# Expert weights' low parts made for whole slabs, and the scatter as two fp32r products with a matrix of zeros and ones

## The chip, the cores and the metric

The kernel runs on one core of one Trainium2 chip. The metric is the device time of one execution in microseconds; lower is better. Times are medians of several runs. The profile shows one execution, with its own time.

## What is computed

Two transformer blocks of two layers each run one after the other over 256 rows of 1024 columns, in float32. The change concerns one part of the second layer of the first block, a mixture of experts: each row goes to 2 of 8 experts, and their results are added with the gates as weights.

```python
def moe_swiglu(x, router_w, router_b, w1, w3, w2):
    logits = (x @ router_w + router_b).astype(jnp.float32)
    top_v, top_i = lax.top_k(logits, TOP_K)
    top_p = jax.nn.softmax(top_v, axis=-1)
    gate = jnp.sum(jax.nn.one_hot(top_i, N_EXPERTS, dtype=jnp.float32) * top_p[..., None], axis=-2)
    out = jnp.zeros_like(x)
    for e in range(N_EXPERTS):
        out = out + gate[..., e:e + 1] * swiglu(x, w1[e], w3[e], w2[e])
    return out
```

An expert has three matrices, 1024 x 2816 twice and 2816 x 1024, 34.6 MB in all.

## The kernel before

**Two parts.** Products of the experts are made with operands split in two: a high part, which is the value rounded to fp32r, and a low part, which is the value minus the high part. One product of full numbers becomes three: high x high, high x low, low x high. ScalarE (ACT) makes the high parts, VectorE (DVE) the low ones, TensorE (PE) the products.

**Items, chunks, slabs.** The router (`moe_route`) finds for each expert which rows it has. One item is one expert with up to 128 rows; here there are eight items. The item loop is written out per engine in `moe_experts`, with a hardware loop (`Fori`) over items, and semaphores between the engines. An item has 11 chunks (`CH` = 11, `LAST` = 10) of 256 hidden columns. A chunk has three slabs of 128 x 2048 (1 MB): `UP_A` and `UP_B`, which hold the two halves (over the 1024 input columns) of both up matrices for this chunk, and `W2`. In the text they are A, B and W2. SyncE (SP) loads them into a ring of nine slots, three chunks deep, and loads a slot anew when its slab's low part is made (`low[k]`). The high and low parts have one buffer per slab kind, so the high part of chunk c+1 follows TensorE's use of chunk c (`used[k]`, counted in halves).

**TensorE's order** in an item: for each chunk c, `up` with A (12 products of 512 columns), `turn` of the hidden values of chunk c-1 (two transposes), `up` with B (12), `down` of chunk c-1 with W2 (12, into banks 0 and 1, which add up over the item). After `down` in chunk 1 comes `scatter` of the item before. After chunk 6 the `weighed` matrix is transposed into bank 7. At the end it turns the last chunk, gathers the next item's rows (`gather`) and does the last `down`.

**Scatter.** `weighed` holds, for each row of the output and each slot of the item, the gate or zero; transposed it is `backT`. `scatter` multiplies it with the item's result `y` in four products of 512 columns in plain fp32, into banks 5, 6, 7 and 5 again. The fourth waits until VectorE has added the first to the output `h` (`added`). The first `down` of an item waits for `y_out`, which frees banks 0 and 1.

**ACT's order** at the start of an item: high part of chunk 0's A in two halves with the two halves of x between them, B's halves, y, W2's halves; then in each chunk the halves of the next chunk's A and B, with `turned` (hidden high part) and the silu between them, and this chunk's W2. **VectorE's order** follows it, one low part behind each high part: at the start A half 0, x low half 0, A half 1, x low half 1, B, W2; then per chunk c: A half 0 of c+1, hidden low part of c-1, A half 1, B half 0, the product of the silu (`hidden`), B half 1, W2 of c in two halves; in chunk 1 then the four additions (`add`). An engine does its instructions in this order; a wait holds up all behind it.

Of the kernel before, what the change touches and what calls it, by code (L numbers as in the profile page):

```python
# [38 lines left out]
P = 128  # L39
# [2014 lines left out]
class MoeSignals:  # L2054
# [3 lines left out]
    def __init__(self, nc, ctx):  # L2058
        sig = lambda name, step=1: Signal(nc, ctx, name, step)
        self.slab = [sig(f"expert_slab{s}", 16) for s in range(SLOTS)]  # L2060
        self.placed, self.weighed, self.gathered = sig("placed"), sig("weighed"), sig("gathered")
        self.x_high, self.x_low = sig("x_high"), sig("x_low")
        self.high = [sig(f"expert_high{k}") for k in range(3)]
        self.low = [sig(f"expert_low{k}") for k in range(3)]
        self.used = [sig(f"expert_used{k}") for k in range(3)]
        self.silu, self.hid, self.turned = sig("moe_silu"), sig("moe_hidden"), sig("moe_turned")
        self.hid_high, self.hid_low = sig("moe_hid_high"), sig("moe_hid_low")
        self.y_out, self.scattered, self.added = sig("y_out"), sig("scattered"), sig("added")
        self.back_turned, self.back_out = sig("back_turned"), sig("back_out")
# [5 lines left out]
def moe_stage(K, T, layer):  # L2075

    nc, arg = K.nc, K.arg  # L2080
    ctx = ExitStack()
    with ctx:
        rows = K.tmp(ctx, "hn_rows", [P, NBLK, DM])

        def first_loads(sp):
            for c in range(3):
                for k, w in enumerate(("moe_w1", "moe_w3", "moe_w2")):
                    sp.dma_start(K.ring_buf[:, 3 * c + k, :], arg[w][c]).then_inc(K.moe.slab[3 * c + k].sem, 16)

# [3 lines left out]
        place, backT = K.tmp(ctx, "place", [P, NBLK, P]), K.tmp(ctx, "backT", [P, NBLK, P])  # L2093
# [9 lines left out]
        moe_route(K, T, layer, rows, slot_of, gate_of, table, place, backT, gather, first_loads)  # L2103
        moe_experts(K, slot_of, gate_of, table, place, backT, gather)


def moe_route(K, T, layer, rows, slot_of, gate_of, table, place, backT, gather, first_loads):
# [4 lines left out]
    with ctx:  # L2112
# [18 lines left out]
        with nc.Block() as block:  # L2131
# [44 lines left out]
            def _(v):  # L2176
# [7 lines left out]
                nc.vector.memset(backT[:, :, :], 0.0).then_inc(M.back_out.sem, 1)  # L2184
# [69 lines left out]
def moe_experts(K, slot_of, gate_of, table, place, backT, gather):  # L2254
# [13 lines left out]
    with ctx:  # L2268
# [6 lines left out]
        y = sb("expert_y", [P, DM])  # L2275
# [6 lines left out]
        with nc.Block() as block:  # L2282
            @block.sync
            def _(sp):
# [7 lines left out]
                with sp.Fori(0, items - 1) as i:  # L2292
                    e = sp.value_load(table[0:1, bass.ds(i, 1)], min_val=0, max_val=NE - 1)
                    for c in range(3, CH):
                        loads(e, c, i * 2 * CH + 2 * (CH + c - 2))
                    following = sp.value_load(table[0:1, bass.ds(i + 1, 1)], min_val=0, max_val=NE - 1)
                    for c in range(3):

                        loads(following, c, i * 2 * CH + 2 * (CH + [9, 10, 8][c] + 1))
                e = sp.value_load(table[0:1, bass.ds(items - 1, 1)], min_val=0, max_val=NE - 1)  # L2300
                for c in range(3, CH):
                    loads(e, c, items * 2 * CH + 2 * (c - 2))
                ple_proj = W.next + DM // 256
                for c in range(CH - 3, CH):
                    for k in range(3):
                        sp.wait_ge(low[k].sem, items * 2 * CH + 2 * (c + 1))
# [7 lines left out]
            def _(t):  # L2314
                for k in range(3):
                    t.sem_inc(used[k].sem, 2)
                    t.sem_inc(low[k].sem, 2 * CH)
                items = t.value_load(count_at, min_val=NE, max_val=MAX_ITEMS)

                def up(c, k, i):  # L2320

                    out = K.bank[2 + c % 2][:, :]
                    for half in range(2):
                        t.wait_ge(low[k].sem, i * 2 * CH + (2 * (CH + c) + half + 1))
# [14 lines left out]
                def down(c, i):  # L2339
                    t.wait_ge(M.hid_low.sem, i * CH + (c + 1))  # L2340
                    if c == 0:
                        t.wait_ge(M.y_out.sem, i + 1)
                    for j in range(2):
                        t.wait_ge(low[W2].sem, i * 2 * CH + (2 * (CH + c) + j + 1))
# [7 lines left out]
                def scatter(i):  # L2352

                    t.wait_ge(M.y_out.sem, i + 1)
                    t.wait_ge(M.back_out.sem, i + 1)
                    for n in range(4):
                        blk, half = divmod(n, 2)
                        if n == 3:
                            t.wait_ge(M.added.sem, i * 4 + 1)
                        nc.tensor.matmul(K.bank[ADD_BANKS[n]][:, :], backT[:, blk, :], y[:, half * 512:(half + 1) * 512],  # L2360
                                         start=True, stop=True).then_inc(M.scattered.sem, 1)
# [29 lines left out]
            def _(a):  # L2391
# [17 lines left out]
                with a.Fori(0, items) as i:  # L2409
# [6 lines left out]
                    nc.scalar.activation(y[:, :], K.psum[:, 0:DM], ACT.Copy).then_inc(M.y_out.sem, 1)  # L2416
                    for half in range(2):
                        hi(0, W2, half, i)
                    for c in range(CH):
# [14 lines left out]
                        if c == 6:  # L2434

                            a.wait_ge(M.back_turned.sem, i + 1)
                            nc.scalar.activation(backT[:, :, :], BACK[:, 0:2 * P].rearrange("p (b t) -> p b t", t=P),
                                                 ACT.Copy).then_inc(M.back_out.sem, 1)
                    turned(LAST, i)
                a.wait_ge(used[W2].sem, items * 2 * CH + 2)  # L2440
                nc.scalar.activation(y[:, :], K.psum[:, 0:DM], ACT.Copy).then_inc(M.y_out.sem, 1)
# [6 lines left out]
            def _(v):  # L2448
                def lo(c, k, half, i):
                    v.wait_ge(high[k].sem, i * 2 * CH + (2 * c + half + 1))  # L2450
                    nc.vector.tensor_tensor(part(1, k, half), raw(c, k, half), as_f(part(0, k, half)),  # L2451
# [24 lines left out]

                def add(i):
# [37 lines left out]


# [1011 lines left out]
```

## Time and profile before

| what | us |
|---|---|
| median of three runs | 2838.97 |
| lowest, highest | 2838.4, 2840.15 |
| the profiled execution, its own time | 2844.49 |
| its span, from the first to the last instruction | 2842.7 |
| TensorE busy in the span | 2750.7 |
| VectorE busy | 1997.5 |
| ScalarE busy | 1576.8 |

The expert stage takes some 820 us of the span, from about 655 to 1477 us. Engines in the rows: PE is TensorE's products, PEld its weight loads (they overlap products), DVE VectorE, ACT ScalarE, SP SyncE. A line such as L2451 is the line of the kernel; where a helper records an operation, all its calls have one line. Products are pipelined, and their ends in the trace are modelled, so the time that one takes in a row is read from start to start. "x5" behind an operation counts instructions that were put together in one row. A product of plain fp32 stands in the trace as two records.

### The profile page before, as it was taken

Reading aid. Unit: us, or ns where it says so; the run is one execution under the profiler, and the core shown is the slowest. Engines: PE = TensorE matmul, PEld = TensorE weight load, DVE = VectorE, ACT = ScalarE, POOL = GpSimd, SP = SyncE. Lnnn points to the kernel's source line nnn. Section 1 sums busy time; section 2 is a strip of 40 time slices with the busy share of each in tenths; the row PEclk is TensorE's granted clock in tenths of the full one; section 3 lists DMA queues with packets and bytes.
Section 4 is the critical chain, followed back from the end, with each engine's and each line's share of the span. In section 5 each row is a group of like instructions: output and inputs, shape, how many; then the busy total and the mean of one; then the engine's idle time right before and its main releaser. Section 6 shows DMA issues by size and latency. Waiting matters only on the chain. (4 is left out here: it accounts for less than half of the span.)

```text
span 2842.7 us, 48932 instructions
## 1 busy us (share of the span) xinstructions
PE 2750.7 (97%) x19312; PEld 2405.0 (85%) x19312; DVE 1997.5 (70%) x2948; ACT 1576.8 (55%) x2445; POOL 21.6 (1%) x22
## 2 busy tenths in 40 slices
PE   8999999999999999999999999999999999999998
PEld 7849998847787787787778999988998999988898
DVE  7566556568898889889876656675656656676655
ACT  6255445256777777777765435554534434555533
POOL 0100000100000000000000000000000000000000
PEclk9999999999999999999999999999999999999999
DMA  6425533208889889889874556334554556245450
GB/s 261 137 114 205 198 135 121 77 2 350 341 321 369 339 317 377 326 336 363 332 288 171 185 190 179 143 119 171 182 201 153 205 182 201 89 159 196 162 200 35
DMA packets 102358, 599.41 MB, mean 211 GB/s; under 512 B 23212, under 2 KB 28844, under 8 KB 33080
## 3 DMA queue, kind: packets, MB, share of 16 engines
q1 hardware_dynamic: 102200, 597.18, 56.6%
q8 instruction: 114, 1.87, 0.3%
q14 instruction: 44, 0.36, 0.0%
HBM read 594.24 MB, written 6.12 MB: 211 GB/s over the span
## 5 line engine op out<-in xcount | busy, mean ns | idle before, releaser
L2451 DVE TENSOR_TENSOR expert_w_low<-weight_ring,expert_w_high 128x1024 fp32r<-128x1024 f32 x528 | 630.7, 1223 | 62.7 <-ACT expert_w_high L2397 51.8
L2397 ACT ACTIVATE expert_w_high<-weight_ring 128x1024 fp32r<-128x1024 f32 x528 | 555.2, 1059 | 102.8 <-PE psum L2329 55.3
L745 PE MATMUL psum<-hnT_parts,weight_high 128*128 128x256 f32 x3360 | 430.0, 281 | 0.0
L745 PEld LDWEIGHTS psum<-hnT_parts,weight_high 128*128 128x128 f32 x3360 | 417.0, 189 | 7.8
L797 DVE TENSOR_TENSOR weight_low<-weight_ring,weight_high 128x1024 fp32r<-128x1024 f32 x330 | 385.0, 1218 | 11.7 <-ACT weight_high L791 11.7
L791 ACT ACTIVATE weight_high<-weight_ring 128x1024 fp32r<-128x1024 f32 x330 | 334.8, 1053 | 13.1 <-PE psum L762 9.5
L810 ACT ACTIVATE gate_act<-gate_sum 128x256 f32<-128x256 f32 x110 | 46.0, 418 | 497.3 <-DVE gate_sum L857 497.3
L2329 PE MATMUL psum<-expert_w_high,expert_x_high 128*128 128x512 f32 x704 | 288.8, 410 | 2.2 <-DVE expert_x_low L2470 2.0
L2909 PE MATMUL psum<-hnT_parts,slab_high 128*128 128x256 f32 x1440 | 277.1, 288 | 0.0
L2329 PE MATMUL psum<-expert_w_high,expert_x_low 128*128 128x512 f32 x704 | 276.4, 393 | 0.0
L2329 PE MATMUL psum<-expert_w_low,expert_x_high 128*128 128x512 f32 x704 | 274.7, 390 | 0.0
L857 DVE TENSOR_TENSOR gate_sum<-psum,root_rows 128x256 f32<-128x256 f32 x110 | 46.6, 424 | 278.1 <-PE psum L745 272.5
L2909 PEld LDWEIGHTS psum<-hnT_parts,slab_high 128*128 128x128 f32 x1440 | 229.0, 191 | 4.5 <-issue 4.5
L745 PE MATMUL psum<-hnT_parts,weight_low 128*128 128x256 f32 x1680 | 231.8, 281 | 0.0
L745 PEld LDWEIGHTS psum<-hnT_parts,weight_low 128*128 128x128 f32 x1680 | 213.0, 189 | 0.0
L3134 DVE TENSOR_TENSOR slab_low<-weight_ring,slab_high 128x1024 fp32r<-128x1024 f32 x144 | 170.8, 1221 | 53.4 <-ACT slab_high L3012 52.2
L2909 PE MATMUL psum<-hnT_parts,slab_low 128*128 128x256 f32 x720 | 203.8, 283 | 0.0
L2329 PEld LDWEIGHTS psum<-expert_w_high,expert_x_high 128*128 128x128 f32 x704 | 132.6, 188 | 32.8 <-DVE expert_w_low L2451 5.3
L3012 ACT ACTIVATE slab_high<-weight_ring 128x1024 fp32r<-128x1024 f32 (+1 forms) x152 | 149.9, 1027 | 15.7 <-PE psum L2909 10.3
L2329 PEld LDWEIGHTS psum<-expert_w_high,expert_x_low 128*128 128x128 f32 x704 | 132.4, 188 | 29.8
L2329 PEld LDWEIGHTS psum<-expert_w_low,expert_x_high 128*128 128x128 f32 x704 | 133.1, 189 | 26.6 <-issue 1.9
L762 PE MATMUL psum<-weight_high,hid_hi 128*128 128x512 f32 x440 | 137.5, 390 | 3.7 <-issue 3.7
(416 smaller groups left out, 4732.6 us busy)
## 6 DMA issues: line engine op xcount, KB each, us to landing
weight_ring<-in_moe_w SPq DMA_DIRECT2D x264, 1024.0 KB, 7.0
weight_ring<-in_w_in SPq DMA_DIRECT2D x52, 1024.0 KB, 5.8
weight_ring<-in_ffn_w_gate SPq DMA_DIRECT2D x44, 1024.0 KB, 4.9
weight_ring<-in_ffn_w_up SPq DMA_DIRECT2D x44, 1024.0 KB, 6.9
weight_ring<-in_ffn_w_down SPq DMA_DIRECT2D x44, 1024.0 KB, 4.9
weight_ring<-in_ffn_w SPq DMA_DIRECT2D x33, 1024.0 KB, 5.0
weight_ring<-in_w_gate SPq DMA_DIRECT2D x24, 1024.0 KB, 4.9
weight_ring<-in_w_branch SPq DMA_DIRECT2D x24, 512.0 KB, 3.5
```

The lines of the kernel that those rows point to most:

```text
L745: last = nc.tensor.matmul(sums(t, k), w[:, kt, :], x[:, kt, :], start=(m == 0 and kt == 0), stop=(m == 2 and kt == KT - 1))
L762: last = nc.tensor.matmul(K.bank[2 * blk + half][:, :], x[:, t % 3, blk * P:(blk + 1) * P], w[:, half * 512:(half + 1) * 512], start=opens ...
L791: nc.scalar.activation(hi, raw, ACT.Copy).then_inc(split_hi.sem, 1)
L797: nc.vector.tensor_tensor(lo, raw, as_f(hi), ALU.subtract).then_inc(split_lo.sem, 1)
L810: nc.scalar.activation(gate[:, t % 3, :], gate_sum[:, t % 3, :], ACT.Silu).then_inc(silu.sem, 1)
L857: nc.vector.tensor_tensor(gate_sum[:, at, :], sums(t, 0), root_rows[:, :], ALU.mult).then_inc(K.gate_summed.sem, 1)
L2329: last = nc.tensor.matmul(out, x_parts[x][:, kt, :], w[:, j, :], start=(kt == 0 and m == 0), stop=(kt == KT - 1 and m == 2))
L2397: nc.scalar.activation(part(0, k, half), raw(c, k, half), ACT.Copy).then_inc(high[k].sem, 1)
L2451: nc.vector.tensor_tensor(part(1, k, half), raw(c, k, half), as_f(part(0, k, half)), ALU.subtract).then_inc(low[k].sem, 1)
L2909: last = mm(out, w[c][:, half * P:(half + 1) * P], x[a][:, kt, :], start=start, stop=stop)
L3012: copy = lambda out, src: nc.scalar.activation(out, src, ACT.Copy)
L3134: nc.vector.tensor_tensor(low_piece(q), raw_piece(q), as_f(high_piece(q)), ALU.subtract).then_inc(K.split_lo.sem, 1)
```

## The change

1. VectorE's `lo` makes the low part of a whole slab (2048 columns) in place of two halves. It waits for both halves' high part. `low[k]` counts slabs and no longer halves, so TensorE's `up` and `down` and SP's loads wait for whole slabs. In VectorE's order the pairs become single operations: at an item's start x low half 0, A, x low half 1, B, low part of y, W2; per chunk the hidden low part of c-1, A of c+1, the hidden product, B of c+1, W2 of c.
2. `backT` holds zeros and ones, in fp32r. VectorE makes it (`turned_back`, in chunk 7) from the transposed matrix by a comparison with zero, and beside it each slot's gate (`slot_gate`) by a sum over the rows. ACT's copy of `backT` in chunk 6 is gone.
3. ACT scales y by `slot_gate` as it leaves PSUM and writes its high part; VectorE makes its low part (`low_y`) from the same banks. The first `down` of an item and the scatter wait for `y_low`.
4. `scatter` makes two fp32r products, with the high and the low part of y, for each of the four.

```diff
                 def up(c, k, i):
 
                     out = K.bank[2 + c % 2][:, :]
+                    t.wait_ge(low[k].sem, i * CH + (CH + c + 1))
                     for half in range(2):
-                        t.wait_ge(low[k].sem, i * 2 * CH + (2 * (CH + c) + half + 1))
...
                 def down(c, i):
                     t.wait_ge(M.hid_low.sem, i * CH + (c + 1))
                     if c == 0:
-                        t.wait_ge(M.y_out.sem, i + 1)
+                        t.wait_ge(M.y_low.sem, i + 1)
+                    t.wait_ge(low[W2].sem, i * CH + (CH + c + 1))
                     for j in range(2):
-                        t.wait_ge(low[W2].sem, i * 2 * CH + (2 * (CH + c) + j + 1))
...
                     t.wait_ge(M.back_out.sem, i + 1)
                     for n in range(4):
                         blk, half = divmod(n, 2)
                         if n == 3:
                             t.wait_ge(M.added.sem, i * 4 + 1)
-                        nc.tensor.matmul(K.bank[ADD_BANKS[n]][:, :], backT[:, blk, :], y[:, half * 512:(half + 1) * 512],
-                                         start=True, stop=True).then_inc(M.scattered.sem, 1)
...
+                        cols = slice(half * 512, (half + 1) * 512)
+                        nc.tensor.matmul(K.bank[ADD_BANKS[n]][:, :], backT[:, blk, :], y_high[:, cols], start=True, stop=False)
+                        nc.tensor.matmul(K.bank[ADD_BANKS[n]][:, :], backT[:, blk, :], y_low[:, cols],
+                                         start=False, stop=True).then_inc(M.scattered.sem, 1)
...
-                    nc.scalar.activation(y[:, :], K.psum[:, 0:DM], ACT.Copy).then_inc(M.y_out.sem, 1)
+                    nc.scalar.activation(y_high[:, :], K.psum[:, 0:DM], ACT.Copy, scale=slot_gate[:, 0:1]).then_inc(M.y_out.sem, 1)
...
-                        if c == 6:
-
-                            a.wait_ge(M.back_turned.sem, i + 1)
-                            nc.scalar.activation(backT[:, :, :], BACK[:, 0:2 * P].rearrange("p (b t) -> p b t", t=P),
-                                                 ACT.Copy).then_inc(M.back_out.sem, 1)
...
-                def lo(c, k, half, i):
-                    v.wait_ge(high[k].sem, i * 2 * CH + (2 * c + half + 1))
-                    nc.vector.tensor_tensor(part(1, k, half), raw(c, k, half), as_f(part(0, k, half)),
+                def lo(c, k, i):
+                    v.wait_ge(high[k].sem, i * 2 * CH + (2 * c + 2))
+                    nc.vector.tensor_tensor(w_parts[1][:, k, :], K.ring_buf[:, slot(c, k), :], as_f(w_parts[0][:, k, :]),
                                             ALU.subtract).then_inc(low[k].sem, 1)
...
+                def turned_back(i):
+                    v.wait_ge(M.back_turned.sem, i + 1)
+                    nc.vector.tensor_reduce(slot_gate[:, :], BACK[:, 0:2 * P], AX.X, ALU.add)
+                    nc.vector.tensor_scalar(backT[:, :, :], BACK[:, 0:2 * P].rearrange("p (b t) -> p b t", t=P), 0.0, None,
+                                            ALU.is_gt).then_inc(M.back_out.sem, 1)
+
+                def low_y(i):
+                    v.wait_ge(M.back_out.sem, i + 1)
+                    v.wait_ge(M.y_out.sem, i + 1)
+                    nc.vector.scalar_tensor_tensor(y_low[:, :], K.psum[:, 0:DM], slot_gate[:, 0:1], as_f(y_high[:, :]),
+                                                   ALU.mult, ALU.subtract).then_inc(M.y_low.sem, 1)
...
-                    for half in range(2):
-                        lo(0, UP_A, half, i)
-                        x_low(half, i)
-                    for k in (UP_B, W2):
-                        for half in range(2):
-                            lo(0, k, half, i)
+                    x_low(0, i)
+                    lo(0, UP_A, i)
+                    x_low(1, i)
+                    lo(0, UP_B, i)
+                    low_y(i)
+                    lo(0, W2, i)
                     for c in range(CH):
-                        if c < LAST:
-                            lo(c + 1, UP_A, 0, i)
                         if c:
                             turned(c - 1, i)
                         if c < LAST:
-                            lo(c + 1, UP_A, 1, i)
-                            lo(c + 1, UP_B, 0, i)
+                            lo(c + 1, UP_A, i)
                         v.wait_ge(M.silu.sem, i * CH + (c + 1))
                         nc.vector.tensor_tensor(hidden[:, :], gate[:, c % 2, :], K.bank[2 + c % 2][:, 256:512],
                                                 ALU.mult).then_inc(M.hid.sem, 1)
                         if c < LAST:
-                            lo(c + 1, UP_B, 1, i)
+                            lo(c + 1, UP_B, i)
                         if c:
-                            for half in range(2):
-                                lo(c, W2, half, i)
+                            lo(c, W2, i)
                         if c == 1:
                             add(i)
                         if c == 4:
                             weigh(i)
                             put_in_place(i + 1)
+                        if c == 7:
+                            turned_back(i)
                     turned(LAST, i)
+                low_y(items)
                 add(items)
```

Left out: the new semaphore and tiles, the counts in SP's waits (halved, the same slabs), and the zeroing of `slot_gate` and `backT` in the router.

## Rows read from the trace of the kernel before

**Rows 1.** The page: the span and the instructions in it

```profile
span 2842.7 us, 48932 instructions
```

**Rows 2.** Windows, one item: length, busy us (instructions) per engine, granted clock, DMA

```profile
965.96:1067.19 101.23, 100.68 (x462) 81.27 (x461) 90.25 (x99) 77.58 (x92) 0.00 (x0) 1.00 0.87 341
```

**Rows 3.** Costliest groups: line, engine, operation, shapes, count | busy, mean ns | idle before

```profile
L2451 DVE TENSOR_TENSOR expert_w_low<-weight_ring,expert_w_high 128x1024 fp32r<-128x1024 f32 x528 | 630.7, 1223 | 62.7 <-ACT expert_w_high L2397 51.8
```

**Rows 4.** Waits, 654 to 1482 us: us in total, times, longest

```profile
PEld psum L2360 <- DVE h L2482: 10.7, 8, 1.4
...
PEld psum L2329 <- DVE expert_w_low L2451: 5.3, 8, 2.2
```

**Rows 5.** Timeline of an item's start: start us, us, engine, line, operation [idle before]

```profile
959.39 2.53 DVE L2451 TENSOR_TENSOR expert_w_low<-weight_ring,expert_w_high 128x1024 fp32r<-128x1024 f32 x2 [1.67 <-ACT expert_w_high L2397]
959.60 1.06 ACT L2397 ACTIVATE expert_w_high<-weight_ring 128x1024 fp32r<-128x1024 f32 x1 [0.24 <-PE psum L2347]
...
961.83 0.42 DVE L2474 TENSOR_TENSOR expert_hid_low<-psum,expert_hid_high 128x256 fp32r<-128x256 f32 x1
...
965.03 0.68 DVE L2470 TENSOR_TENSOR expert_x_low<-psum,expert_x_high 128x512 fp32r<-128x512 f32 x1
...
965.96 0.48 PE L2329 MATMUL psum<-expert_w_high,expert_x_high 128*128 128x512 f32 x1
...
966.16 1.03 ACT L2416 ACTIVATE expert_y<-psum 128x1024 f32<-128x1024 f32 x1 [0.28 <-PE psum L2347]
966.28 0.39 PE L2329 MATMUL psum<-expert_w_low,expert_x_high 128*128 128x512 f32 x1
...
968.16 5.76 DVE L2451 TENSOR_TENSOR expert_w_low<-weight_ring,expert_w_high 128x1024 fp32r<-128x1024 f32 x5 [0.18 <-ACT expert_w_high L2397]
...
971.30 0.39 PE L2329 MATMUL psum<-expert_w_high,expert_x_low 128*128 128x512 f32 x1
971.71 0.19 PEld L2329 LDWEIGHTS psum<-expert_w_high,expert_x_high 128*128 128x128 f32 x1 [0.45 <-DVE expert_w_low L2451]
```

**Rows 6.** Timeline of the same item's scatter

```profile
979.38 3.49 DVE L2451 TENSOR_TENSOR expert_w_low<-weight_ring,expert_w_high 128x1024 fp32r<-128x1024 f32 x3
...
980.26 2.73 PE L2360 MATMUL psum<-expert_y,backT 128*128 128x512 f32 x6
...
982.79 2.58 DVE L2482 TENSOR_TENSOR h<-h,psum 128x512 f32<-128x512 f32 x4
...
983.52 1.13 PE L2360 MATMUL psum<-expert_y,backT 128*128 128x512 f32 x2 [0.52 <-DVE h L2482]
```

**Rows 7.** Groups by shape on VectorE: count | busy us, mean ns | idle before

```profile
L560 DVE TENSOR_TENSOR slab_low<-weight_ring,slab_high 128x2048 fp32r<-128x2048 f32 x3 | 6.9, 2292 | 5.7 <-ACT slab_high L552 5.7
...
L477 DVE SCALAR_TENSOR_TENSOR hnT_parts<-psum,cols,hnT_parts 128x256 fp32r<-128x256 f32 x88 | 39.4, 480 | 24.5 <-ACT hnT_parts L472 24.1
...
L1957 DVE TENSOR_REDUCE negmax<-logit 128x2 f32<-128x256 f32 x16 | 6.7, 420 | 0.5
```

**Rows 8.** The page, DMA issues: count, KB each, us to landing

```profile
weight_ring<-in_moe_w SPq DMA_DIRECT2D x264, 1024.0 KB, 7.0
```

**Rows 9.** Timeline of TensorE: three products after idle stretches

```profile
119.03 0.39 PE L1394 MATMUL psum<-zb,AkT 64*64 64x64 f32 x6 [3.04 <-issue]
...
2370.66 0.60 PE L464 MATMUL psum<-norm_diag,h 128*128 128x128 f32 x3 [2.90 <-DVE norm_diag L452]
...
2582.76 0.44 PE L2933 MATMUL psum<-shape_consts,prob 128*128 128x128 f32 x2 [2.36 <-DVE prob L3185]
```

**Rows 10.** Windows of TensorE alone: length, busy us (products), granted clock, DMA

```profile
119.60:123.01 3.41, 3.41 (x30) 0.50 0.02 5
...
2370.70:2376.00 5.30, 5.15 (x42) 1.00 0.96 248
2584.02:2587.43 3.41, 3.41 (x20) 0.50 0.75 252
```

**Rows 11.** Windows of all engines: 36 products in the first and a later item

```profile
661.05:670.95 9.90, 9.90 (x37) 7.97 (x38) 9.38 (x10) 8.82 (x10) 0.00 (x0) 0.83 1.02 424
965.96:974.57 8.61, 8.58 (x37) 6.73 (x37) 8.43 (x9) 8.05 (x9) 0.00 (x0) 1.00 1.01 426
```

More of the change, by code:

```diff
@@ L2068, in __init__ @@
         self.y_out, self.scattered, self.added = sig("y_out"), sig("scattered"), sig("added")
+        self.y_low = sig("y_low")
         self.back_turned, self.back_out = sig("back_turned"), sig("back_out")
@@ L2092, in moe_stage @@
         table = K.tmp(ctx, "item_table", [1, 32], I32)
-        place, backT = K.tmp(ctx, "place", [P, NBLK, P]), K.tmp(ctx, "backT", [P, NBLK, P])
+        place, backT = K.tmp(ctx, "place", [P, NBLK, P]), K.tmp(ctx, "backT", [P, NBLK, P], F32R)
+        slot_gate = K.tmp(ctx, "slot_gate", [P, 1])
         def gather(kts):
@@ L2101, in gather, with moe_route @@
                     last.then_inc(K.moe.gathered.sem, 1)
-        moe_route(K, T, layer, rows, slot_of, gate_of, table, place, backT, gather, first_loads)
-        moe_experts(K, slot_of, gate_of, table, place, backT, gather)
-def moe_route(K, T, layer, rows, slot_of, gate_of, table, place, backT, gather, first_loads):
+        moe_route(K, T, layer, rows, slot_of, gate_of, table, place, backT, slot_gate, gather, first_loads)
+        moe_experts(K, slot_of, gate_of, table, place, backT, slot_gate, gather)
+def moe_route(K, T, layer, rows, slot_of, gate_of, table, place, backT, slot_gate, gather, first_loads):
     nc, M = K.nc, K.moe
@@ L2183, in _ @@
                 nc.vector.memset(counts[:, 3, :], 1.0)
-                nc.vector.memset(backT[:, :, :], 0.0).then_inc(M.back_out.sem, 1)
+                nc.vector.memset(slot_gate[:, :], 0.0)
+                nc.vector.memset(as_f(backT[:, :, :]), 0.0).then_inc(M.back_out.sem, 1)
                 v.wait_ge(*act("root"))
@@ L2251, in moe_route, with moe_experts @@
     K.bias_in.advance(1)
-def moe_experts(K, slot_of, gate_of, table, place, backT, gather):
+def moe_experts(K, slot_of, gate_of, table, place, backT, slot_gate, gather):
     nc, arg, W, M = K.nc, K.arg, K.weights, K.moe
@@ L2274, in moe_experts @@
         hid_parts = [sb(n, [P, 256], F32R) for n in ("expert_hid_high", "expert_hid_low")]
-        y = sb("expert_y", [P, DM])
+        y_high, y_low = (sb(n, [P, DM], F32R) for n in ("expert_y_high", "expert_y_low"))
         count_at = table[0:1, 2 * MAX_ITEMS:2 * MAX_ITEMS + 1]
@@ L2294, in _ @@
                     for c in range(3, CH):
-                        loads(e, c, i * 2 * CH + 2 * (CH + c - 2))
+                        loads(e, c, i * CH + (CH + c - 2))
                     following = sp.value_load(table[0:1, bass.ds(i + 1, 1)], min_val=0, max_val=NE - 1)
                     for c in range(3):
-                        loads(following, c, i * 2 * CH + 2 * (CH + [9, 10, 8][c] + 1))
+                        loads(following, c, i * CH + (CH + [9, 10, 8][c] + 1))
                 e = sp.value_load(table[0:1, bass.ds(items - 1, 1)], min_val=0, max_val=NE - 1)
                 for c in range(3, CH):
-                    loads(e, c, items * 2 * CH + 2 * (c - 2))
+                    loads(e, c, items * CH + (c - 2))
                 ple_proj = W.next + DM // 256
@@ L2305, in _ @@
                     for k in range(3):
-                        sp.wait_ge(low[k].sem, items * 2 * CH + 2 * (c + 1))
+                        sp.wait_ge(low[k].sem, items * CH + (c + 1))
                     freed = [n for n in range(W.next, W.next + SLOTS) if n % SLOTS // 3 == c % 3]
@@ L2316, in _ @@
                     t.sem_inc(used[k].sem, 2)
-                    t.sem_inc(low[k].sem, 2 * CH)
+                    t.sem_inc(low[k].sem, CH)
                 items = t.value_load(count_at, min_val=NE, max_val=MAX_ITEMS)
@@ L2352, in scatter @@
                 def scatter(i):
-                    t.wait_ge(M.y_out.sem, i + 1)
+                    t.wait_ge(M.y_low.sem, i + 1)
                     t.wait_ge(M.back_out.sem, i + 1)
@@ L2433, in _ @@
                                 hi(c, W2, half, i)
-                        if c == 6:
-                            a.wait_ge(M.back_turned.sem, i + 1)
-                            nc.scalar.activation(backT[:, :, :], BACK[:, 0:2 * P].rearrange("p (b t) -> p b t", t=P),
-                                                 ACT.Copy).then_inc(M.back_out.sem, 1)
                     turned(LAST, i)
                 a.wait_ge(used[W2].sem, items * 2 * CH + 2)
-                nc.scalar.activation(y[:, :], K.psum[:, 0:DM], ACT.Copy).then_inc(M.y_out.sem, 1)
+                nc.scalar.activation(y_high[:, :], K.psum[:, 0:DM], ACT.Copy, scale=slot_gate[:, 0:1]).then_inc(M.y_out.sem, 1)
                 load_sqrt(K)
```

## Prediction, made before the kernel was run

> **What bounds the kernel now.** The change touches only the expert stage of the odd layer: eight rounds of the item loop between about 661 and 1472 us of the profiled span [rows 1]. I read the windows first. In a full item of 101.23 us TensorE is busy for 100.68 us and VectorE for 90.25 us at a granted clock of 1.00, which is 2.4 GHz [rows 2]. So TensorE's order of instructions is the path, and VectorE, with 66 low parts of 1.22 us per item [rows 3], is only a tenth behind it. The waits of the stage say the same: TensorE waits in two places only, once per item each, for a low part at the first product of chunk 1 (5.3 us over eight items) and for VectorE's addition inside the scatter (10.7 us) [rows 4]. Nothing in the stage waits for a slab from HBM.
>
> The timeline of one item's start shows why those two places are thin. (A, B and W2 are a chunk's three slabs, `up` and `down` TensorE's products with them.) Products of 512 columns start every 0.228 us: 22 steps lie between the second product at 966.28 and the 24th at 971.30 [rows 5]. So one `up` of 12 products takes 2.74 us, and a chunk (36 products and a turn) about 8.4 us. At 968.16 VectorE begins five low parts that last 5.76 us without a pause; the third is what the weight load at 971.71 waited 0.45 us for [rows 5]. In a steady chunk VectorE has one or two microseconds in hand; at the start of an item it has none. After chunk 1 it is still late: the scatter starts at 980.26, VectorE does low parts until 982.8 and only then the four additions, and the fourth scatter product, which needs the first addition's bank, starts at 983.52 after a wait [rows 6].
>
> **The change part by part.**
>
> *Low parts of whole slabs.* Six of 1.22 us per chunk become three. The form stands in the trace elsewhere: 128x2048 takes 2.292 us [rows 7]. Five queued halves take 5.76 us, so one costs 1.13 us (5.76 less the 0.09 by which the last end lags, over five) [rows 5]; a queued whole, with the same 0.09 overlap, costs 2.20 us against 2.27 for two halves. VectorE gains 0.07 us per slab, 2.3 us per item, off the path. What costs is when the results come. A half was ready 1.2 us after its own high part; a whole is ready 2.3 us after the second high part, and TensorE now waits for all of it. In a steady chunk the whole of chunk c+1 is still made some 1.5 us before its `up`, by the sum of one `up`, ACT's high part of 1.05 us and 2.29 us against 8.4 us. I count nothing there; without that cover it would be up to 1.1 us per slab.
>
> Here the rule bears that I weighed most. VectorE is busy 89% of an item [rows 2]. The Trainium skill (Perfetto Trace Analysis, Optimizing Scalar/DVE Operations) says that larger operations help where the engine is saturated, and that where it isn't but causes bubbles on another engine, breaking operations up may let work finish sooner. By its first half the time would fall; by its second, which speaks against this edit, it would rise. The rows show an engine that is saturated only at the item's start, and the wait there is for one result.
>
> *Low part of y.* New on VectorE, between the low parts of chunk 0's second and third slab: 1024 columns from PSUM, scaled, minus the high part. The same form with 256 columns takes 0.480 us [rows 7]; 768 more at the 1.044 ns per column that 1223 and 2292 ns for 1024 and 2048 give [rows 3, 7] make 1.28 us. It can't cost under 0.48, nor much above 2.2; I take 1.28. It is queued ahead of the third slab's low part and of all of chunk 1. ACT's y is done by 967.2 [rows 5], before VectorE gets there, so its wait costs nothing; scaling by a column adds some 0.1 us to ACT at most, beside other work.
>
> *Back matrix.* ACT loses one copy of 256 columns. VectorE gets in chunk 7 a reduction of 256 columns (0.42 us [rows 7]) and a comparison of as many, taken as the same: 0.8 us where it has 1 to 2 us in hand. Nothing; bounds 0 and 0.8 us per item.
>
> *Scatter.* Each plain fp32 product is two records, eight for four, at 0.43 us a record: six in 2.73 us, the last of which shows 0.59 us [rows 6]. That is 3.43 us. Eight products at 0.228 us take 1.82 us [rows 5], 1.6 us less. The first three no longer matter, though: the fourth waits for the first addition either way.
>
> *SP and the queues.* The loads wait for the same slabs with whole counts. The ring holds three chunks, so a freed slot's next slab is wanted more than a chunk (8.4 us) later, and a load lands 7.0 us after its issue [rows 8]; a slot freed up to a microsecond later stays hidden in that. If the cover went, the delay would be that same microsecond.
>
> **The sum, laid on the item that starts at 966** [rows 5, 6]. Handing a result from VectorE or ACT on costs about 0.05 us, from TensorE 0.2 us, and the first product after a wait 0.1 us.
> 1. The last slab's second high part ends at 960.66. Its low part runs to 962.98 instead of 961.91, the hidden low part (0.42 us) to 963.3, x low half 0 (0.68 us) to 963.9, the low part of slab A to 966.1, x low half 1 to 966.7. `up` starts at 966.85, not 965.96.
> 2. Slab B's low part runs to 968.9, y's to 970.1, W2's to 972.3, chunk 1's A to 974.5. TensorE is through chunk 0 at 972.3 and waits **2.2 us**; chunk 1 starts at 974.6, not 971.72.
> 3. TensorE ends the A half at 977.4 and the turn at 977.6. ACT's hidden high part is out at 978.2, VectorE's at 978.65; ACT's second A high part is out at 979.15, its low part runs to 981.5, the hidden product to 981.8, B's low part to 984.2. W2's second high part needs the end of `down` (983.1) and is out at 984.35; its low part runs to 986.7, and the first addition to 987.3.
> 4. TensorE has done `up` B by 980.35, `down` by 983.1 and three scatter products by 984.45. It waits **2.9 us** for that addition and ends the scatter at 987.9. Before it ended at 983.52 + 0.1 + 2 x 0.43 = 984.48.
>
> So an item costs 3.4 us more, with the scatter's saving counted. The steady chunks give none of it back, since TensorE is the bound there. Items 1 to 7: 7 x 3.4 = 23.8 us. The first item's TensorE starts slower, at a clock of 0.83 [rows 11], so its chunk 1 is reached later and waits less: between 0 and 3.4, I take 2. After the last item y's low part stands in the chain (+1.3 +0.1) and the faster products return most (the additions follow one another at 0.6 us): between -1.6 and +1.4, I take +0.3. Together 26 us.
>
> **The clock.** The two new idle stretches, 2.2 and 2.9 us, recur in every item; the items from the second on have nothing near them now, and a clock of 1.00. Elsewhere in this trace TensorE stands idle for 1.84 to 3.7 us ahead of further work fifteen times; in thirteen a stretch at 0.50 (1.2 GHz) goes with it or follows. Shown are the first, the last and one of the two exceptions, 2.90 us with no fall [rows 9, 10]. One such stretch costs 1.3 to 1.7 us: the 36 products of chunk 0 and half of chunk 1 take 9.90 us at a mean clock of 0.83, and 8.61 us, of which 0.45 us was a wait, at 1.00 [rows 5, 11]. I take 1.45 us. Fifteen idle stretches (seven items with two, the first with one) x 13/15 x 1.45 us = 18.9 us. A slow stretch in chunk 1 also delays the turn that VectorE's queue waits for, so the second wait doesn't shrink.
>
> Total 26 + 18.9 = +45 us. The profiled execution took 2844.49 us, 1.8 us of it around its span of 2842.7 us [rows 1]; it would become 2889. The median of the runs is 5.5 us lower, and I carry the difference to it: 2838.97 + 45 = **2884 us**.
>
> **The rivals.**
> *A. Waits without the clock's fall.* The exceptions show that an idle stretch of 2.9 us can pass [rows 9, 10]. Then +26 us: 2865 us. If only one of the two stretches per item is followed by a fall, 2875 us, which I count to my forecast.
> *B. Faster.* The scatter's saving (1.6 us x 9) stands alone if VectorE reaches chunk 1's low part before TensorE does. The price is 14 us: 2825 us. It decides at the low part of chunk 1's A: it would have to end by 971.6 instead of 974.5. For it speaks that VectorE loses work in sum; against it, that its five queued parts at 968.16 already end too late and 1.28 us is put ahead of them [rows 5]. It would need the order of the engine's queue to be other than the code's.
> *C. The waits are real but short*, about a third, because ACT, freed of a copy and no longer paced by halves, hands things on earlier: +4 to +18 us, 2843 to 2857 us; its lower end is no change.
> *D. VectorE becomes the bound of steady chunks*: its sum of 3 x 2.29 + 2 x 0.42 = 7.7 us per chunk is 0.7 us from 8.4 us. If a hand-over of 0.3 us per chunk slipped onto the path, 70 chunks would add 20 us: 2904 us.
>
> **How the numbers follow.** Forecast (both waits, most followed by a fall) 0.58, its own range 2873 to 2896. A 0.20, B 0.07, C 0.09 (0.04 of it within 0.2%), D 0.06. The range leaves out B, most of C and D: 2858 to 2896. What a measurement of this kernel can tell from no change is about 0.2%, 5.7 us. Faster 0.07, same 0.04, slower 0.89.
>
> **What would show it.** The profile after should have items of 105 to 107 us instead of 101.2; TensorE waiting for a low part of the weights 2 us or more at chunk 1, eight times, and some 3 us for the addition inside the scatter; low parts of 2.29 us, 264 of them; a low part of y of about 1.28 us, nine times; and granted clocks under 1.00 inside the items. Items at 104.6 us with a clock of 1.00 would be rival A; items under 101 us, rival B; waits for low parts in every chunk, rival D. I would be wrong from the first step if the whole low part took another time than 2.29 us, or if TensorE didn't wait at chunk 1 at all.

## Result and the profile after

The kernel after takes 2889.18 us (median of four runs, 2882.09 to 2892.44) against 2839.51 us before (the median of four runs): 1.0172 times as long, 95% interval 1.0152 to 1.0192. The profiled execution took 2887.65 us, 43.2 us more than that of before, with a span of 2885.9 us.

The page's head shows no engine that became the bound. TensorE's busy time grew by 7 us, VectorE's fell by 5 us, and the span grew by 43 us:

```profile
span 2885.9 us, 48520 instructions
...
PE 2757.8 (96%) x19312; PEld 2418.6 (84%) x19312; DVE 1992.3 (69%) x2710; ACT 1576.9 (55%) x2437; POOL 21.6 (1%) x22
```

Windows of the expert stage, after (length, busy us and instructions of TensorE, its weight loads, VectorE, ScalarE, GpSimd; granted clock; DMA share and GB/s): two items in sequence, the seven steps from the first item's start to the last's, one of the last items, and the last item up to its last addition.

```profile
975.68:1081.61 105.93, 100.81 (x460) 82.31 (x461) 89.39 (x69) 77.60 (x92) 0.00 (x0) 0.98 0.84 327
869.70:975.68 105.98, 100.86 (x460) 82.40 (x461) 89.38 (x69) 77.60 (x92) 0.00 (x0) 0.98 0.83 326
656.91:1405.73 748.82, 714.12 (x3220) 582.33 (x3221) 625.91 (x477) 543.42 (x638) 0.00 (x0) 0.97 0.82 321
...
1189.19:1298.25 109.06, 103.87 (x461) 84.58 (x461) 89.43 (x69) 77.62 (x92) 0.00 (x0) 0.95 0.81 317
...
1405.73:1517.58 111.85, 103.94 (x468) 84.33 (x468) 89.79 (x70) 76.99 (x94) 0.00 (x0) 0.97 0.86 338
```

The same stretches before:

```profile
661.05:1370.88 709.83, 706.16 (x3220) 570.10 (x3221) 632.15 (x687) 543.83 (x645) 0.00 (x0) 1.00 0.86 339
...
1370.88:1477.81 106.93, 104.53 (x469) 82.68 (x468) 89.27 (x98) 77.38 (x95) 0.00 (x0) 1.00 0.89 353
```

The two items shown take 105.9 and 106.0 us where an item took 101.23 us [rows 2]; the first four steps lie between 105.9 and 106.6 us, the last three between 107.5 and 109.1 us, and the mean of all seven is 107.0 us (101.4 us before). Seven steps cost 39.0 us more (748.82 - 709.83), the last item with its scatter 4.9 us; together 43.9 us, which is the span's 43.2 us and 0.7 us that the rest of the program gave back. TensorE's busy share fell (714 of 749 us, was 706 of 710), and so did the clock, from 1.00 to 0.97.

VectorE's groups in the stage, after (count | busy us, mean ns | idle before). They answer to [rows 3, 7]: 264 whole low parts of 2.291 us, y's low part 1.279 us, the reduction and the comparison 0.42 us each.

```profile
L2451 DVE TENSOR_TENSOR expert_w_low<-weight_ring,expert_w_high 128x2048 fp32r<-128x2048 f32 x264 | 604.1, 2291 | 73.8 <-ACT expert_w_high L2402 67.0
...
L2486 DVE SCALAR_TENSOR_TENSOR expert_y_low<-psum,slot_gate,expert_y_high 128x1024 fp32r<-128x1024 f32 x9 | 11.5, 1279 | 4.3 <-ACT expert_y_high L2441 4.3
...
L2479 DVE TENSOR_REDUCE slot_gate<-psum 128x1 f32<-128x256 f32 x8 | 3.3, 418 | 0.0
L2480 DVE TENSOR_SCALAR backT<-psum 128x256 fp32r<-128x256 f32 x8 | 3.3, 415 | 0.0
```

What ended TensorE's waits after, from the waits between 640 and 1560 us (us in total, times, longest), which answers to [rows 4]. PEld is the weight load ahead of a product:

```profile
PEld psum L2332 <- DVE expert_w_low L2451: 27.0, 16, 2.9
PEld psum L2364 <- DVE h L2494: 24.9, 8, 3.1
...
PE psum L2332 <- DVE expert_w_low L2451: 13.8, 8, 1.9
...
PE psum L2332 <- DVE expert_x_low L2470: 6.7, 8, 2.8
```

The item that starts at 975.68, in the timeline after (start us, us, engine, line, operation [idle before]); it answers to [rows 5, 6]:

```profile
971.63 0.42 DVE L2474 TENSOR_TENSOR expert_hid_low<-psum,expert_hid_high 128x256 fp32r<-128x256 f32 x1
...
972.56 2.28 DVE L2451 TENSOR_TENSOR expert_w_low<-weight_ring,expert_w_high 128x2048 fp32r<-128x2048 f32 x1
...
974.50 0.61 PE L2350 MATMUL psum<-expert_w_high,expert_hid_low 128*128 128x512 f32 x2
974.76 0.68 DVE L2470 TENSOR_TENSOR expert_x_low<-psum,expert_x_high 128x512 fp32r<-128x512 f32 x1
...
975.68 0.49 PE L2332 MATMUL psum<-expert_w_high,expert_x_high 128*128 128x512 f32 x1 [0.57 <-DVE expert_x_low L2470]
...
977.56 1.28 DVE L2486 SCALAR_TENSOR_TENSOR expert_y_low<-psum,slot_gate,expert_y_high 128x1024 fp32r<-128x1024 f32 x1
978.76 4.48 DVE L2451 TENSOR_TENSOR expert_w_low<-weight_ring,expert_w_high 128x2048 fp32r<-128x2048 f32 x2
...
991.90 0.39 PE L2364 MATMUL psum<-expert_y_high,backT 128*128 128x512 f32 x1
...
993.06 0.40 PE L2365 MATMUL psum<-expert_y_low,backT 128*128 128x512 f32 x1
993.19 2.29 DVE L2451 TENSOR_TENSOR expert_w_low<-weight_ring,expert_w_high 128x2048 fp32r<-128x2048 f32 x1 [0.16 <-ACT expert_w_high L2402]
995.40 2.68 DVE L2494 TENSOR_TENSOR h<-h,psum 128x512 f32<-128x512 f32 x4
996.13 0.29 PEld L2364 LDWEIGHTS psum<-expert_y_high,backT 128*128 128x128 f32 x1 [3.11 <-DVE h L2494]
996.13 0.79 PE L2364 MATMUL psum<-expert_y_high,backT 128*128 128x512 f32 x1 [2.67 <-DVE h L2494]
```

And TensorE alone at chunk 1 of the same item:

```profile
981.04 0.39 PE L2332 MATMUL psum<-expert_w_high,expert_x_low 128*128 128x512 f32 x1
983.29 0.50 PE L2332 MATMUL psum<-expert_w_high,expert_x_high 128*128 128x512 f32 x1 [1.86 <-DVE expert_w_low L2451]
```

VectorE works without a pause from 972 to 983 and still hands chunk 1's first low part over at 983.24, when TensorE has stood since 981.27 (981.04 and one product of 0.228 us): 2.0 us. At 993.29 (993.06 and the same 0.228 us) the pairs of three scatter products are done; VectorE makes chunk 1's W2 low part first, then adds, and the fourth product's pair starts at 996.13: 2.84 us. The idle numbers in brackets are shorter by 0.17 us, because a product's modelled end comes that much after the time from its start to the next start.

A fall of the clock is in this text a stretch whose granted clock is 0.50 throughout, 1.2 in place of 2.4 GHz. Four of those after; the second begins at 995.54, while TensorE stands in the wait just shown, the third is a long one behind a scatter's wait, the fourth lies behind a chunk 1's wait:

```profile
889.73:893.14 3.41, 3.03 (x7) 2.45 (x8) 2.21 (x4) 0.00 (x0) 0.00 (x0) 0.50 0.79 264
...
995.54:998.95 3.41, 2.82 (x7) 2.24 (x8) 2.42 (x4) 0.00 (x0) 0.00 (x0) 0.50 0.75 245
...
1101.35:1108.18 6.83, 6.13 (x14) 4.67 (x15) 2.52 (x5) 1.06 (x1) 0.00 (x0) 0.50 0.86 332
1196.92:1200.34 3.42, 3.42 (x9) 2.65 (x10) 2.36 (x2) 0.67 (x1) 0.00 (x0) 0.50 1.02 429
```

Ten such stretches, two of them of 6.83 us, begin in or just behind one of the two waits in the eight items. The scatter's wait has one in every item. Chunk 1's wait is 2.0 us in seven items, and two of these have one; in the first item that wait is 0.9 us and has none. (Another stretch, at the start of the first item, stands before as well.)

### The profile page after: what moved, and what is told of

Same layout as the page of the kernel before. It is cut to its first block and busy times, and to the rows that moved or that the text cites. A ratio compares the mean times of both kernels' runs of the same rounds, so it can differ in the third digit from the quotient of the medians.

```text
span 2885.9 us, 48520 instructions
## 1 busy us (share of the span) xinstructions
PE 2757.8 (96%) x19312; PEld 2418.6 (84%) x19312; DVE 1992.3 (69%) x2710; ACT 1576.9 (55%) x2437; POOL 21.6 (1%) x22
## 5 line engine op out<-in xcount | busy, mean ns | idle before, releaser
L2451 DVE TENSOR_TENSOR expert_w_low<-weight_ring,expert_w_high 128x2048 fp32r<-128x2048 f32 x264 | 604.1, 2291 | 73.8 <-ACT expert_w_high L2402 67.0
L2332 PE MATMUL psum<-expert_w_low,expert_x_high 128*128 128x512 f32 x704 | 281.0, 399 | 0.0
```

The costliest lines, as they stand in the source:

```text
L2332: last = nc.tensor.matmul(out, x_parts[x][:, kt, :], w[:, j, :], start=(kt == 0 and m == 0), stop=(kt == KT - 1 and m == 2))
L2451: nc.vector.tensor_tensor(w_parts[1][:, k, :], K.ring_buf[:, slot(c, k), :], as_f(w_parts[0][:, k, :]), ALU.subtract).then_inc(low[k].sem, 1)
```

## Experiments

The theory was: whole low parts come too late at an item's start, y's low part in the same queue makes it worse, TensorE waits twice per item, and the clock's falls behind these waits add to them. A ratio is to the kernel before, run on the same chip beside it (2838.96 us for e1 to e4, 2840.2 us for e5 to e8), with its 95% interval. The edits are shortened: lines are joined, and counts in waits that change with them are left out.

### e1_whole_only: whole low parts without the new scatter

The kernel before with whole slabs in every chunk; its scatter, y and `backT` stay.

```diff
-for half in range(2): lo(0, UP_A, half, i); x_low(half, i)
+x_low(0, i); lo(0, UP_A, i); x_low(1, i); lo(0, UP_B, i); lo(0, W2, i)
...
-if c < LAST: lo(c + 1, UP_B, 1, i)
+if c < LAST: lo(c + 1, UP_B, i)
```

> The kernel before with whole low parts alone (with the order of VectorE's work that goes with them); the scatter stays plain fp32 and y has no low part. Theory (the whole low parts are the cause, by the lateness of the first chunks' low parts on VectorE): waits of 1 to 2 us at chunk 1's first product and of 1.5 to 2 us in the scatter, items of 104.9 us without a fall of the clock and about 106 with it: 2869 to 2880 us. Rival (the low part of y, new in VectorE's queue, is the cause): items stay near 101.2 us, 2836 to 2846 us.

Measured: 2862.38 us, 1.0082 (1.0066 to 1.0099); items of 104.4 us and a clock of 1.00.

```profile
657.07:1389.07 732.00, 709.36 (x3220) 570.52 (x3221) 614.44 (x456) 545.17 (x645) 0.00 (x0) 1.00 0.84 328
971.44:1075.88 104.44, 101.14 (x460) 81.33 (x461) 87.74 (x66) 77.82 (x93) 0.00 (x0) 1.00 0.84 331
```

Its two waits in the timeline, at chunk 1 and in the scatter:

```profile
978.41 0.50 PE L2329 MATMUL psum<-expert_w_high,expert_x_high 128*128 128x512 f32 x1 [1.23 <-DVE expert_w_low L2451]
991.25 1.13 PE L2360 MATMUL psum<-expert_y,backT 128*128 128x512 f32 x2 [1.50 <-DVE h L2482]
```

The whole low parts, with the order of VectorE's work that goes with them, lengthen both waits, from 0.2 to 1.4 us and from 0.7 to 1.7 us, delay the item's first product by 0.7 us, and cost 3.2 us per item; the rival, that y's low part is the cause, falls. Joining and order were not tried apart. The measured time lies 7 us under the expected range: items of 104.9 us, and of 106 us with a fall of the clock, were expected; they took 104.4 us, and no fall followed either wait.

### e2_scatter_only: the new scatter with low parts of halves

The kernel after with halves in every chunk, in the order of before.

```diff
-lo(0, UP_B, i); low_y(i); lo(0, W2, i)
+for half in range(2): lo(0, UP_B, half, i)
+low_y(i)
+for half in range(2): lo(0, W2, half, i)
```

> The kernel after with low parts of halves as before; the two fp32r products, the gate on y and y's low part stay. Theory (whole low parts): the wait at chunk 1 grows to about 1.2 us only, the scatter's wait to 1.9 us, against 1.6 us saved by the products: items of 101.5 to 102.4 us, 2842 to 2850 us. Rival (low part of y): items of 105 us or more, 2875 to 2890 us.

Measured: 2846.79 us, 1.0025 (1.0012 to 1.0039); items of 101.62 us. The waits:

```profile
968.17 0.50 PE L2332 MATMUL psum<-expert_w_high,expert_x_high 128*128 128x512 f32 x1 [0.96 <-DVE expert_w_low L2451]
979.98 0.50 PE L2364 MATMUL psum<-expert_y_high,backT 128*128 128x512 f32 x1 [1.67 <-DVE h L2494]
```

So the second half of the change by itself costs 0.4 us per item: its products are 1.6 us shorter, and the waits for a VectorE that has 1.28 us more to do (0.9 us longer at chunk 1, 1.15 us in the scatter) take that and a little more. That makes 3 us for eight items; where the rest of the 8 us between the medians lies, the trace doesn't settle. The parts alone cost 23 and 8 us, 31 in sum; together they cost 50.

### e3_fill_waits: products that nobody reads in both waits

The kernel after; the second edit stands in `scatter` ahead of the fourth product.

```diff
+if c == 1: unread_products(K, 4, K.bank[7])
 up(c, UP_A, i)
...
+unread_products(K, 5, K.bank[4])
 t.wait_ge(M.added.sem, i * 4 + 1)
```

> The kernel after with products that nobody reads put into TensorE's two waits: four plain fp32 products of 256 columns (some 0.43 us each) ahead of chunk 1, five ahead of the scatter's fourth product. Theory (the falls of the clock add to the waits): the granted clock stays at 1.00 through the items from the second on, the waits for VectorE end at the same places, items of 104.5 to 105 us: 2865 to 2870 us. Rival (the falls cost nothing of their own, since TensorE has to wait anyway): 2885 to 2892 us, or more, since the products stand in TensorE's way.

Measured: 2869.06 us, 1.0122 (1.0097 to 1.0147), 20 us under the kernel after with more work on TensorE. The clock is 1.00 through the seven steps (one stretch at 0.50 is left, at the first item's start, as before), the items take 104.5 us, and the wait for the addition ends where it did, 20.36 us behind the item's start (20.45 us in the kernel after):

```profile
656.07:1389.29 733.22, 724.65 (x3346) 594.45 (x3347) 625.31 (x477) 543.78 (x638) 0.00 (x0) 1.00 0.84 328
971.09:1075.58 104.49, 103.30 (x479) 84.76 (x479) 89.25 (x69) 77.55 (x92) 0.00 (x0) 1.00 0.85 331
```

```profile
991.45 0.51 PE L2365 MATMUL psum<-expert_y_high,backT 128*128 128x512 f32 x1 [0.52 <-DVE h L2497]
```

By the medians the waits cost 30 us and the falls of the clock the other 20. By the ratios the difference is less, 14 us (1.0172 and 1.0122): one of e3's four runs took 2882.01 us. The traces place 15.6 us of it in the seven steps (748.82 and 733.22 us); most of the rest lies at the last scatter and behind it, where a stretch of 10.24 us at 0.50 stands after and one of 3.41 us in e3, which is part of it. In the traces of e1 and e2 no fall lies behind the two waits, and their 31 us in sum agree with these 30: what the whole change costs beyond its parts is, to within the noise, the falls. One fall costs 1.4 us (an item of 105.93 against 104.49).

### e4_add_first: the additions ahead of chunk 1's W2 low part

```diff
 lo(c + 1, UP_B, i)
-if c: lo(c, W2, i)
 if c == 1: add(i)
+if c: lo(c, W2, i)
```

> The kernel after with one move: VectorE does the four additions of the scatter ahead of chunk 1's W2 low part, not behind it. Theory (the second wait is VectorE's queue order): the wait in the scatter falls from 2.9 to about 0.5 us, the wait at chunk 1 stays at 2.2 us, one fall of the clock per item at most: items of 102.1 to 102.5 us, 2846 to 2852 us. Rival (the delay lies in the low parts as such and comes out at the next product that needs one): items stay at 105 us or more, 2878 to 2890 us.

Measured: 2848.71 us, 1.0036 (1.0021 to 1.0051). Time and items came as expected, the waits a little shorter. Two items in sequence, one with a fall of the clock and one without, and TensorE's waits in the first:

```profile
960.55:1064.38 103.83, 101.20 (x461) 82.44 (x461) 89.18 (x69) 77.61 (x92) 0.00 (x0) 0.98 0.85 333
1064.38:1166.64 102.26, 99.62 (x460) 81.29 (x461) 89.16 (x69) 77.63 (x92) 0.00 (x0) 1.00 0.86 339
```

```profile
968.16 0.51 PE L2332 MATMUL psum<-expert_w_high,expert_x_high 128*128 128x512 f32 x1 [1.86 <-DVE expert_w_low L2451]
980.08 0.50 PE L2364 MATMUL psum<-expert_y_high,backT 128*128 128x512 f32 x1 [0.22 <-DVE h L2494]
```

Two lines moved take 40 of the 50 us back. The scatter's wait was queue order: the low part of chunk 1's W2 is not wanted until `down` a chunk later. The wait at chunk 1 is the 2.0 us of the kernel after, but it was followed by a fall of the clock in one of the seven items that have it. That fall cost 1.6 us.

### e8_fill_scatter: only the scatter's wait filled

```diff
+unread_products(K, 5, K.bank[4])
 t.wait_ge(M.added.sem, i * 4 + 1)
```

> The kernel after with unread products in the scatter's wait only, not in the one ahead of chunk 1. Theory (nearly all falls of the clock follow the wait of 2.8 us, few that of 2.0 us): the clock falls in at most two or three of eight items, 2866 to 2874 us. Rival (either wait brings a fall on, as I predicted): a fall in six or seven items, 2876 to 2882 us.

Measured: 2878.07 us, 1.0137 (1.0108 to 1.0166). The theory of this run falls: the clock fell behind chunk 1's wait in five of the seven items that have it, here in the second of two in sequence:

```profile
974.93:1079.50 104.57, 101.61 (x470) 83.23 (x471) 89.24 (x69) 77.62 (x92) 0.00 (x0) 1.00 0.84 331
1079.50:1185.72 106.22, 103.21 (x471) 84.32 (x471) 89.27 (x69) 77.65 (x92) 0.00 (x0) 0.98 0.83 326
```

The time lies in the rival's range, the five falls between the two or three of the theory and the six or seven of the rival. A wait of 2.0 us is followed by a fall in two items of seven after, in one of seven in e4 and in five of seven here, so its length alone doesn't decide. What else does was not settled; each count is from one execution, and executions of one kernel differ too (e4's ten runs lie between 2843.83 and 2864.32 us).

### e5_halves_add_first, e6_before_add_first and e7_low_y_later: what is left when the waits are gone

The first edit is made to e2_scatter_only (e5) and to the kernel before (e6). e7 is e5 with the second: y's low part from behind slab B of chunk 0 to behind the hidden product of chunk 0.

```diff
-if c: for half in range(2): lo(c, W2, half, i)
 if c == 1: add(i)
+if c: for half in range(2): lo(c, W2, half, i)
...
-low_y(i)
+if c == 0: low_y(i)
```

> The kernel after with low parts of halves (as in e2_scatter_only) and the four additions ahead of chunk 1's W2 low parts (as in e4_add_first). Theory (only VectorE's lateness at the item's start cost time): the scatter's wait falls to 0.1 to 0.2 us, so its faster products count (1.6 us per item), the wait at chunk 1 stays at some 1.2 us: items of 99.7 to 100 us, 2826 to 2831 us, under the kernel before. Rival (the faster products never count, since something else in the chunk takes the time back): 2840 to 2847 us.

> The kernel before with the additions ahead of chunk 1's W2 low parts, nothing else. Theory: its scatter's wait of 0.7 us goes, chunk 1's wait of 0.3 us stays: items of 100.3 to 100.5 us, 2831 to 2834 us. Against e5_halves_add_first it gives what the two fp32r products and y's low part are worth together: 4 to 6 us for the eight items. Rival: no change, 2838 to 2841 us.

> As e5_halves_add_first, with y's low part behind the hidden product of chunk 0 in VectorE's queue. Theory: the wait at chunk 1 falls from 1.2 to about 0.5 us, but up B's second half then waits some 0.6 us: 99.5 to 99.8 us per item, 2825 to 2831 us, little different from e5. Rival (y's low part is all of that wait): 0.7 us per item less, 2820 to 2825 us.

Measured: e5 2832.53 us, 0.9970 (0.9956 to 0.9984); e6 2834.63 us, 0.9975 (0.9962 to 0.9989); e7 2832.63 us, 0.9979 (0.9962 to 0.9995). One item of e5, e6 and e7, each:

```profile
960.70:1060.71 100.01, 99.04 (x461) 81.23 (x461) 91.48 (x102) 77.37 (x91) 0.00 (x0) 1.00 0.88 346
```

```profile
958.30:1058.71 100.41, 100.37 (x461) 81.36 (x461) 90.33 (x99) 77.57 (x92) 0.00 (x0) 1.00 0.87 345
```

```profile
954.84:1054.69 99.85, 99.47 (x462) 81.10 (x461) 91.50 (x102) 77.42 (x91) 0.00 (x0) 1.00 0.88 347
```

What is left of the waits, e5's at chunk 1 and e7's at the second half of chunk 1's `up` with B:

```profile
967.37 0.50 PE L2332 MATMUL psum<-expert_w_high,expert_x_high 128*128 128x512 f32 x1 [0.97 <-DVE expert_w_low L2451]
```

```profile
965.61 0.50 PE L2332 MATMUL psum<-expert_w_high,expert_x_high 128*128 128x512 f32 x1 [0.25 <-DVE expert_w_low L2451]
```

All three beat the kernel before. The items came within 0.1 us of what was expected; the medians lie 0.6 to 1.6 us above the expected ranges. Most of the gain is the move of the additions (e6: 0.8 us per item), which needs nothing of the change. The two fp32r products with y's low part are worth 0.4 us per item more by the traces; by the medians e5 and e6 are 2.1 us apart, where 4 to 6 were expected, and can't be told apart. With y's low part moved back the 1.1 us at chunk 1 become 0.3 us, and 0.4 us come up at `up` with B: the item changes by 0.2 us, too little to see in the time, as the theory had it.

## Why the prediction was right

**Direction and size.** 2884 us was forecast, with 2873 to 2896 for the forecast's own case; 2889.18 us came. The sum said 45 us more; the medians lie 50 us apart, the two profiled executions 43.2 us, that of before being a long one (2844.49 us, 5 us above its median).

**Step 1** (start of `up`): 0.9 us later, forecast from the last W2's whole low part and from slab A's between the halves of x. After, TensorE waits there for x's low part in each of the eight items, 6.7 us in all, 2.8 of them in the first; in the item shown its last `down` product, the second of the pair at 974.50, starts at 974.73 and `up` at 975.68, 0.72 us over the usual 0.23.

**Step 2** (chunk 1): 2.2 us forecast, 2.0 us after in seven items, 0.9 us in the first, which was expected to wait less. The whole low parts and y's low part take what rows of other stages gave, 2.291 and 1.279 us for 2.292 and 1.28. That the forms were to be had elsewhere in the trace made this step safe. One reading was off: of the eight waits for a low part before [rows 4] seven lie at chunk 1 and come to 3.1 us; the eighth, the longest with 2.2 us, is the first item's start. Nothing in the sum went by it.

**Steps 3 and 4** (scatter): 2.9 us forecast, 2.84 us after; e4 shows that the order of the additions was its cause. The shorter products counted only behind the wait, as said.

**Sum without the clock**: 3.4 us per item; e3, without falls, has 3.3 (104.49 - 101.23). Its seven steps cost 23.4 us (733.22 - 709.83), where the terms for them come to 22.4 (2 and six times 3.4). The whole, 26 us, stands against 30 in e3's median, but in the last scatter e3's unread products stand in the way: the fourth product starts at 1500.94 us there, when the addition that it needs has ended at 1497.67.

**The clock**: 13 falls of 1.45 us forecast, 19 us. After, ten stretches came, two of them twice as long; against e3 they cost 15.6 us in the seven steps, where nine of them lie (1.4 us for each 3.41 us at 0.50). The price of one was right; which wait they follow was not. I gave both waits the same share, 13 of 15. The wait of 2.84 us had a fall in eight items of eight, the one of 2.0 us in two of seven. The share was a count over stretches of 1.84 to 3.7 us [rows 9, 10], and it was too coarse for the shorter ones: e2's wait of 1.8 us in the scatter had no fall behind it in any of eight items. That the two long stretches made up for part of the missing falls was luck.

**Nothing where nothing was counted.** In the steady chunks TensorE's products wait for no weight's low part. The waits list eight products in the stage that do, the ones at chunk 1; of the sixteen weight loads the other eight stand at the items' starts. A steady chunk takes 8.42 us after and 8.44 us before (the fourth of an item, each):

```profile
1006.45:1014.87 8.42, 8.42 (x40) 6.93 (x38) 7.62 (x6) 6.92 (x8) 0.00 (x0) 1.00 0.46 161
```

```profile
992.94:1001.38 8.44, 8.44 (x39) 6.93 (x38) 7.90 (x10) 6.93 (x8) 0.00 (x0) 1.00 0.61 228
```

Slab A's low part is ready 1.6 us ahead of its `up` there; the forecast's 1.5 us agrees, though the terms it names leave 2.3 us (8.4 less 2.74, 1.05 and 2.29), and VectorE stands idle for 0.8 us of that chunk (0.5 us before), less than the one or two microseconds in hand that the prediction gave it. The reduction and the comparison (0.83 us) in chunk 7 and SP's loads cost nothing that the trace shows. The comparison took 0.415 us, as the reduction.

**The rivals.** A, the waits without falls, is what e3 makes of the kernel: 2869 us, for 2865 forecast. B, faster, needed a VectorE that reaches chunk 1 in time, and no run with the new products quite has that. The nearest, halves with the additions moved (e5, e7), lie 7.7 and 7.6 us under the kernel before, where I had put B's price at 14 us; 5.6 of the 7.7 us are the move of the additions (e6), and of the 1.6 us that the products save per item 0.4 us are left, as TensorE waits 1.1 us at chunk 1 in e5 and 0.2 us in e6. C didn't come, as the waits have nearly their forecast size, and D didn't, as no steady chunk waits for a low part.

**Larger operations or smaller ones.** The Trainium skill (Perfetto Trace Analysis, Optimizing Scalar/DVE Operations) says that an engine which isn't saturated but causes bubbles on another may do better with broken-up instructions. e1 bears it out with 3.2 us per item, for an engine busy 84% of an item (87.74 of 104.44 us; 89% before).

## What to carry to other kernels

Joining two operations saved 2.5 us per item on their own engine (e1: VectorE busy 87.74 us, 90.25 before), delayed their first result, and cost 3.2 us per item in sum; look for the place where a consumer waits for that one result, here the start of each item, and price it there, not by the engine's busy share. On an in-order queue, ask of each entry when it is wanted: two lines put in that order were worth 40 us after and 5 to 6 us before. Idle stretches of two or three microseconds on TensorE that recur may have to be counted twice, once as waiting and once as what runs at half clock behind them: here 2.84 us brought a fall every time, 2.0 us in one to five items of seven, and waits of 1.8 us and less in none.

## What the runs showed of the hardware that was not expected

The same wait of 2.0 us ahead of the same product was followed by a stretch at half clock in one item of seven (e4), two (after) or five (e8). What else goes on in the item may matter, or it may differ from execution to execution; these runs don't tell. Filling the two waits with products that nobody reads kept the clock at 1.00 through 733 us, but for one stretch at the first item's start, and made the kernel 20 us faster by the medians (15.6 us in that stretch), while TensorE did 63 products (126 records) more in it.
